# A PE transpose written as a plain matmul by the identity, in an HGRN2 / S5 decoder step on one core

## The chip, the cores and the metric

The kernel runs on one NeuronCore of a Trainium2 chip. The metric is the device time of one execution in microseconds, median over the runs shown. All inputs and outputs are float32 in HBM.

## The reference

Two layers of a decoder trunk are applied to a prompt of 256 tokens and to 8 sample sequences of 8 tokens, 320 tokens of width 1024 in all. Every sub-layer is wrapped in a normalisation that is modulated by a conditioning vector.

```python
for layer in range(DEPTH):                       # DEPTH = 2
    sh1, sc1, g1, sh2, sc2, g2 = _modulation(c, ada_w[layer], ada_b[layer])
    h = _rmsnorm(x, norm_w[layer, 0]) * (1.0 + sc1) + sh1
    if layer % 2 == 0:  m, s_new = _hgrn2_mixer(h, ...)      # gated linear recurrence, 8 heads
    else:               m, xr, xi = _s5_mixer(h, ...)        # complex diagonal scan, then a GLU
    x = x + g1 * m
    h = _rmsnorm(x, norm_w[layer, 1]) * (1.0 + sc2) + sh2
    if layer % 2 == 0:  f = _swiglu(h, ffn_w_in, ffn_w_out)
    else:               f = _moe_swiglu(h, w_router, b_router, moe_w_in, moe_w_out)   # top 2 of 8
    x = x + g2 * f
return _rmsnorm(x, final_norm_w), ...
```

A transpose of a block appears nowhere in this mathematics. The kernel needs it because the matmul engine contracts over partitions: activations are kept with the model dimension on partitions, while inputs, outputs, conditioning rows and gated expert activations come out with tokens or sequences on partitions.

## The kernel before, in words

There is no scheduler. Each engine has its own instruction stream, written out by hand, and the streams meet in semaphores. The stages, in order of time of the profile (rounded):

- 0 to 90 us: the inputs are loaded and turned (`xin` into `xT`, 24 transposes), the S5 constants are made on VectorE (DVE), the first four pairs of modulation blocks are multiplied (`mod_rows`, L493) and turned (`mod_turn`, four transposes of 9 rows each), the S5 rows `ssr` are turned (19 transposes of 32 rows), and a norm is taken (L527).
- 90 to 243 us: the HGRN input projection (L546, L570), with the S5 matrices turned between (32 transposes, the loop over `bexp` and `cexp`).
- 270 to 580 us: the HGRN recurrence, in 22 units of one token tile and one level. The keys are turned first (24 transposes). Twelve more modulation pairs are multiplied and turned between the units.
- 580 to 930 us: output projection (L682), gate and up (L697), down (L722) of the dense SwiGLU, each with plain float32 matmuls.
- 946 to 1230 us: the S5 scan in 16 windows, on DVE and GpSimd (POOL), with eight modulation pairs and then six transposes of the final states (`fin`) on TensorE (PE).
- 1230 to 1376 us: the GLU (L784), the router (L797, L799), 24 transposes of the normalised tokens (`htok`), and the gather of the first expert's tokens (L831).
- 1376 to 2272 us: eight experts. Weights are split into a rounded part and a rest on ScalarE (ACT), DVE and POOL, and each product is three matmuls of type fp32r (L845). An expert has eleven steps. Step s multiplies gate and up (24 matmuls of 256 columns each), turns the gated block of the step before (`turn`, two transposes of 112 rows), and multiplies the down part of the step two before (12 matmuls of 512 columns). After the steps come the gather of the next expert (L831), the scatter (L924) and three transposes of the gates (`turn_gates`).
- 2272 to 2309 us: last residual, norm, 24 transposes of the output, and the store.

All transposes are issued by one helper, `tr`, defined in the TensorE stream at L455 to L457. In it the data block `in_` is the stationary operand (the one that LDWEIGHTS loads) and a slice of the 128x128 identity `ident` streams past it. Every transpose therefore carries line 457 in the profile.

Of the kernel before, what the change touches and what calls it, by code (L numbers as in the profile page):

```python
# [73 lines left out]
def trunk(nc, I, outs, prep):  # L74
    with ExitStack() as ctx:
# [5 lines left out]
        def sem(name):  # L81
            if name not in sems:
                sems[name] = ctx.enter_context(nc.semaphore(name))
            return sems[name]
# [47 lines left out]
        ident = const[:, C_ID:C_ID + P]  # L132
# [321 lines left out]
        def _(pe):  # L454
            def tr(out, in_, k):  # L455

                return pe.transpose(out, in_, ident[0:k, 0:k])  # L457

            def arrived(n, more=0):
                pe.wait_ge(slab_in[n % RING], (n // RING + 1) * 16 + more * 16)  # L460
# [3 lines left out]
            pe.wait_ge(sem("ld_const"), 16)  # L464
            pe.wait_ge(sem("ld_rows"), 80)
            tr(PS[:, 4, 0:49], rowA, 49)
            tr(PS[:, 4, 64:160], rowB, 96).then_inc(sem("vecs_psum"), 1)
            pe.wait_ge(sem("silu_c"), 1)
            for k in range(KT):
                last = tr(PS[:, 5, 16 * k:16 * k + NC], crow[:, k * P:(k + 1) * P], NC)  # L470
# [118 lines left out]
            for u, (i, L) in enumerate(units):  # L589
# [12 lines left out]
                for h in range(H):  # L602
                    kq = ekq[b % 4][:, h, 0:n] if L else None
                    if u in masked:
# [3 lines left out]
                                         stop=True, skip_group_check=True)  # L608
                        continue
                    for s0 in range(0, P, 2 * L):  # L610
                        c = (h % 4) * P + s0 + L
                        last = pe.matmul(PS[s0:s0 + L, h // 4, c:c + L], kq[:, s0:s0 + L], kq[:, s0 + L:s0 + 2 * L],
                                         start=False, stop=(L == 16 and h % 4 == 3), skip_group_check=True)
# [27 lines left out]
                for part in range(H * n // 512):  # L641
# [3 lines left out]
                    for h in range(part * 512 // n, (part + 1) * 512 // n):  # L645
# [3 lines left out]
                                         stop=(i == 0), skip_group_check=True)  # L649
# [3 lines left out]
                        if i == 2:  # L653
                            for b in range(NB):
                                last = pe.matmul(o[:, b * NS:(b + 1) * NS], st0[:, b, h, :],
                                                 hf[:, h, NP + b * NS:NP + (b + 1) * NS],
                                                 start=False, stop=(b == NB - 1), skip_group_check=True)
# [11 lines left out]
            for c in range(5):  # L669
                last = pe.matmul(PS[:, c, :], const[:, C_ONE:C_ONE + P], hbflat[:, c * 512:(c + 1) * 512],  # L670
                                 start=True, stop=True)
# [122 lines left out]
            for i in range(TT):  # L794
                n = TOK[i]
                for k in range(KT):
                    pe.matmul(PS[0:n, 4, 16 * i:16 * i + NE], hT[:, k, i * P:i * P + n], wr[:, k, :],  # L797
                              start=(k == 0), stop=False)
                last = pe.matmul(PS[0:n, 4, 16 * i:16 * i + NE], const[0:1, C_ONE:C_ONE + n], br[:],  # L799
                                 start=False, stop=True)  # L800
# [12 lines left out]
            for i in range(TT):  # L813
                n = TOK[i]
                for m in range(i):
                    pe.matmul(PS[0:n, 5, 16 * i:16 * i + NE], const[:, C_ONE:C_ONE + n], rt[:, 2, m, :],
                              start=(m == 0), stop=False)
                pe.matmul(PS[0:n, 5, 16 * i:16 * i + NE], const[0:n, C_BEFORE:C_BEFORE + n], rt[0:n, 2, i, :],
                          start=(i == 0), stop=True)
            for m in range(TT):  # L820
                last = pe.matmul(PS[:, 5, 64:64 + NE], const[0:TOK[m], C_ONE:C_ONE + P], rt[0:TOK[m], 2, m, :],
                                 start=(m == 0), stop=(m == TT - 1))
# [33 lines left out]
            with pe.Fori(0, n_pass) as ps:  # L856
                with pe.Fori(0, NE) as e:
# [63 lines left out]
                    for dt in range(KT):  # L921
                        if dt >= 2:
                            pe.wait_ge(sem("scatter_read"), it * KT + KT + dt - 1)
                        pe.matmul(PS[:, dt % 2, 0:T], yexp[0:CAP, dt * P:(dt + 1) * P], pickT[0:CAP, :],  # L924
                                  start=True, stop=True).then_inc(sem("scatter_psum"), 1)
# [803 lines left out]
```

## Time and profile before

| | |
|---|---|
| time, median of 3 runs | 2310.93 us (2310.78 to 2311.82) |
| the profiled execution | 2310.93 us, its span 2309.1 us |
| PE busy | 1916.0 us, 83% of the span, 10216 matmul records |
| PE weight loads (PEld) | 1434.2 us, 62% |
| DVE busy | 1221.6 us, 53% |
| ACT busy | 774.5 us, 34% |
| POOL busy | 611.3 us, 26% |
| mean granted TensorE clock | 0.889 of full |
| the chain that ended last | PE 72%, DVE 22%, ACT 3%; line 457 has 2% of it |

The chain is the piece of the profile that matters most here: it follows, from the last instruction backwards, what each piece of work waited for. A piece of work that gets longer moves the end only where it stands on this chain, or where it outgrows the cover of what stands beside it. The share of busy time does not tell this. The granted clock tells at which of its two levels, 2.4 GHz (1.00) or 1.2 GHz (0.50), TensorE ran in a stretch.

### The profile page before, as it was taken

What the parts mean: (1) busy time and instruction counts of PE and PEld (TensorE: products, weight loads), DVE (VectorE), ACT (ScalarE), POOL (GpSimd) and SP (SyncE); (2) the same over time, 40 slices, a digit from 0 to 9 for tenths busy, and PEclk for the clock granted to TensorE, in tenths of its full rate; (3) what the DMA queues carried; (4) which work ended last, traced back from release to release, by engine and by line L of the source; (5) the groups of instructions that cost most, each with busy time, mean ns of one, the idle gap of its engine ahead of it and who ended that gap; (6) DMA issues with size and microseconds to landing.
All of it is one profiled execution on the core that took longest, in us unless ns stands there. A gap on an engine that the chain in (4) does not pass through costs nothing.

```text
span 2309.1 us, 26950 instructions
## 1 busy us (share of the span) xinstructions
PE 1916.0 (83%) x10216; PEld 1434.2 (62%) x10216; DVE 1221.6 (53%) x1486; ACT 774.5 (34%) x813; POOL 611.3 (26%) x308
## 2 busy tenths in 40 slices
PE   4899597764799999455657789999999999999995
PEld 2577373343567767212215579797979797979794
DVE  3300413346300000699992247677777676767775
ACT  1111200011011100111111147575757575757572
POOL 0000202130297000354550003242423232324240
PEclk7899768777899999777668879999999999999998
DMA  5534423320623334121212449898989888898984
GB/s 160 154 113 152 128 73 129 109 91 0 200 91 129 125 100 136 37 73 55 73 55 76 161 151 328 273 327 274 326 281 319 291 310 300 309 300 309 301 309 156
DMA packets 365798, 420.47 MB, mean 182 GB/s; under 512 B 17948, under 2 KB 339757, under 8 KB 365494
## 3 DMA queue, kind: packets, MB, share of 16 engines
q1 hardware_dynamic: 363542, 413.02, 54.3%
q10 hardware_dynamic: 2064, 4.19, 0.7%
q0 software_dynamic: 144, 2.62, 0.3%
q8 instruction: 30, 0.49, 0.1%
q14 instruction: 18, 0.15, 0.0%
HBM read 410.86 MB, written 8.95 MB: 182 GB/s over the span
## 4 chain that ended last, share of the span: by engine, by line
PE 72%; DVE 22%; ACT 3%; issue 2%; DMA 0%; SPq 0%; DVEq 0%; ACTq 0%
PE PS L845 30%; DVE arena L1148 12%; PE PS L697 8%; PE PS L493 5%; PE PS L546 5%; PE PS L722 4%; PE PS L831 3%; PE PS L784 3%; DVE exact L1148 2%; PE PS L570 2%; DVE arena L1429 2%; PE PS L457 2%; DVE hT L1148 2%; PE PS L682 2%; PE PS L924 1%
## 5 line engine op out<-in xcount | busy, mean ns | idle before, releaser
L845 PE MATMUL PS<-exact 128*112 128x256 f32 (+1 forms) x5280 | 770.4, 305 | 26.2 <-DVE exact L1148 24.1
L845 PEld LDWEIGHTS PS<-exact 128*112 128x112 f32 x5280 | 685.2, 175 | 95.2 <-DVE exact L1148 32.0
L1148 DVE TENSOR_TENSOR exact<-arena,exact 128x2048 fp32r<-128x2048 f32 (+1 forms) x162 | 320.8, 1984 | 128.0 <-ACT exact L1087 126.5
L1604 POOL TENSOR_TENSOR arena<-arena 128x512 f32<-128x512 f32 (+4 forms) x154 | 226.8, 1494 | 422.6 <-ACT arena L1056 327.3
L1087 ACT ACTIVATE exact<-arena 128x2048 fp32r<-128x2048 f32 x162 | 309.8, 1913 | 41.6 <-PE PS L845 41.5
L1148 DVE TENSOR_TENSOR arena<-arena 128x128 f32<-128x128 f32 (+7 forms) x399 | 262.5, 710 | 67.7 <-ACT arena L1012 54.6
L1604 POOL TENSOR_TENSOR exact<-arena,exact 128x1024 fp32r<-128x1024 f32 x56 | 192.1, 3436 | 258.4 <-ACT exact L1087 258.4
L1148 DVE TENSOR_TENSOR exact<-ring,exact 128x2048 fp32r<-128x2048 f32 (+1 forms) x104 | 229.9, 2217 | 48.9 <-ACT exact L1087 47.9
L1604 POOL TENSOR_TENSOR exact<-ring,exact 128x1024 fp32r<-128x1024 f32 x32 | 103.8, 3245 | 495.3 <-ACT exact L1087 495.3
L493 PE MATMUL PS<-ring,siluc 128*9 128x256 f32 x768 | 204.9, 432 | 13.8 <-ACT work L969 12.6
L1087 ACT ACTIVATE exact<-ring 128x2048 fp32r<-128x2048 f32 x104 | 198.0, 1912 | 20.5 <-PE PS L845 20.5
L697 PE MATMUL PS<-hT,ring 128*128 128x320 f32 x704 | 192.8, 437 | 12.5 <-DVE hT L1172 12.5
L697 PEld LDWEIGHTS PS<-hT,ring 128*128 128x128 f32 x704 | 135.4, 192 | 69.9 <-DVE hT L1172 13.0
L493 PEld LDWEIGHTS PS<-ring,siluc 128*9 128x9 f32 x768 | 74.8, 101 | 143.2 <-issue 55.3
L1148 DVE TENSOR_TENSOR arena<-arena,PS 112x256 f32<-112x256 f32 (+2 forms) x162 | 78.7, 490 | 99.9 <-PE PS L627 80.8
L750 PE MATMUL PS<-arena 128*32 128x320 f32 x128 | 37.1, 730 | 109.8 <-DVEq L1434 109.8
L1148 DVE TENSOR_TENSOR arena<-work,PS 128x320 f32 x22 | 10.7, 488 | 182.8 <-PE PS L697 182.8
L546 PE MATMUL PS<-hT,ring 128*128 128x320 f32 x384 | 105.5, 438 | 0.0
L722 PE MATMUL PS<-arena,ring 128*128 128x320 f32 x352 | 95.0, 433 | 1.1 <-DVEq L1403 1.1
L546 PEld LDWEIGHTS PS<-hT,ring 128*128 128x128 f32 x384 | 74.2, 193 | 31.1 <-issue 1.4
L750 PEld LDWEIGHTS PS<-arena 128*32 128x32 f32 x128 | 9.0, 156 | 129.0 <-DVEq L1434 118.4
L722 PEld LDWEIGHTS PS<-arena,ring 128*128 128x128 f32 x352 | 66.8, 190 | 29.3 <-issue 1.6
(195 smaller groups left out, 1691.5 us busy)
## 6 DMA issues: line engine op xcount, KB each, us to landing
arena<-in_moe_w_in SPq DMA_DIRECT2D x109, 1024.0 KB, 7.5
ring<-in_moe_w_in SPq DMA_DIRECT2D x75, 1024.0 KB, 9.2
arena<-in_moe_w_out SPq DMA_DIRECT2D x56, 1024.0 KB, 5.1
ring<-in_ada_w SPq DMA_DIRECT2D x48, 1024.0 KB, 5.2
ring<-in_moe_w_out SPq DMA_DIRECT2D x33, 1024.0 KB, 7.4
ring<-in_ffn_w_in SPq DMA_DIRECT2D x22, 1024.0 KB, 6.0
ring<-in_hgrn_w_in SPq DMA_DIRECT2D x16, 1024.0 KB, 5.5
ring<-in_ffn_w_out SPq DMA_DIRECT2D x16, 704.0 KB, 5.5
```

Of the source, the lines that this page charges most:

```text
L457: return pe.transpose(out, in_, ident[0:k, 0:k])
L493: last = pe.matmul(PS[0:NC, bank, half * 256:half * 256 + 256], siluc[:, k, :], ring[:, n % RING, k * 256:k * 256 + 256], start=(k == 0), ...
L546: last = pe.matmul(PS[:, h % 4, 0:T], ring[:, h // 2, k * 256 + (h % 2) * P:k * 256 + (h % 2) * P + P], hT[:, k, :], start=(k == 0), stop= ...
L570: last = pe.matmul(PS[0:TOK[i], g % 4, 0:256], hT[:, k, i * P:i * P + TOK[i]], ring[:, j, k * 256:k * 256 + 256], start=(k == 0), stop=(k ...
L697: last = pe.matmul(PS[:, 2 * (t % 2) + m, 0:T], ring[:, (n + m) % RING, k * 256 + sub * P:k * 256 + sub * P + P], hT[:, k, :], start=(k == ...
L722: last = pe.matmul(PS[:, c, 0:T], ring[:, (n + k // 11) % RING, (k % 11) * P:(k % 11 + 1) * P], mid[:, k, :], start=(k == 0), stop=(k == F ...
L784: last = pe.matmul(PS[:, 2 * sub + m, 0:T], ring[:, (n + m) % RING, k * 256 + sub * P:k * 256 + sub * P + P], hT[:, k, :], start=(k == 0), ...
L831: last = pe.matmul(PS[:, 6 + half, k * P:k * P + CAP], htok[0:TOK[i], i, kk * P:(kk + 1) * P], pick[0:TOK[i], i, :], start=(i == 0), stop= ...
L845: last = pe.matmul(out, a[x], w[y], start=first and m == 0, stop=end and m == 2)
L1087: A(wparts[0][:, j % HRING, :], eslab(j), ACT.Copy).then_inc(sem("rounded"), 1)
L1148: return V.tensor_tensor(out, a, b, op)
L1604: return G.tensor_tensor(out, a, b, op)
```

## The change

The helper now issues an ordinary matmul with the same two operands, where it issued the transpose instruction of the engine. The call sites, the operands, the semaphores and the order of the instructions on all five engines stay as they were; only the kind of the instruction differs. The result is the same block, turned.

```diff
         def _(pe):
             def tr(out, in_, k):
 
-                return pe.transpose(out, in_, ident[0:k, 0:k])
+                return pe.matmul(out, in_, ident[0:k, 0:k], start=True, stop=True)
```

## Rows read from the trace of the kernel before

**Rows 1.** Line 457: engine, operation, tiles, records: duration min/median/max ns, start us, forms.
```profile
L457 PE MATMUL PS<-const,arena x298: 220/260/476, 6.1 to 2273.2; 112*128 112x112 f32 x88, 128*128 128x128 f32 x28, 32*128 32x32 f32 x10, 128*112 128x128 f32 x9
...
L457 PE MATMUL PS<-const,work x96: 196/203/272, 55.5 to 1222.8; 9*128 9x9 f32 x96
...
L457 PE MATMUL PS<-const,hT x72: 420/421/477, 270.1 to 2302.3; 128*128 128x128 f32 x48, 128*64 128x128 f32 x24
```
**Rows 2.** Costliest groups, the gate and up matmuls: records, busy us, mean ns.
```profile
L697 PE MATMUL PS<-hT,ring 128*128 128x320 f32 x704 | 192.8, 437 | 12.5 <-DVE hT L1172 12.5
```
**Rows 3.** Chain of waits, plain float32 matmuls: start us, us, engine, line, records.
```profile
307.63 3.51 PE PS L655 x16
...
394.41 3.78 PE PS L607 x16
```
**Rows 4.** Chain of waits in an expert: one turn, one step, the gather.
```profile
1643.39 0.20 PE PS L457 x2
1643.59 8.44 PE PS L845 x60
...
1689.54 8.06 PE PS L831 x48
```
**Rows 5.** Chain of waits, transposes on it outside the expert steps.
```profile
90.00 1.12 PE PS L457 x4
...
196.45 3.67 PE PS L457 x32
...
270.06 5.73 PE PS L457 x24
...
293.51 0.36 PE PS L457 x4
...
504.15 0.34 PE PS L457 x4
...
1222.51 0.54 PE PS L457 x4
...
1223.33 1.48 PE PS L457 x6
...
1331.91 5.33 PE PS L457 x24
...
2297.35 5.40 PE PS L457 x24
```
**Rows 6.** Timeline of the first stage: start, us, work, in brackets idle before and releaser.
```profile
35.34 1.29 PE L457 MATMUL PS<-const,arena 64*128 64x64 f32 x8 [21.88 <-DVE xT L1245]
...
56.24 7.08 PE L493 MATMUL PS<-ring,siluc 128*9 128x256 f32 x32 [0.33 <-ACT work L969]
...
72.45 1.35 PE L457 MATMUL PS<-const,arena 32*128 32x32 f32 x19 [0.29 <-DVE mod L1148]
73.97 6.27 PE L527 MATMUL PS<-hT,const 128*128 128x320 f32 x16 [0.16 <-ACT hT L951]
```
**Rows 7.** Timeline at the start of the fourth expert, TensorE.
```profile
1714.53 3.08 PE L845 MATMUL PS<-exact 128*112 128x256 f32 x24 [1.29 <-DVE exact L1148]
...
1722.22 3.06 PE L845 MATMUL PS<-exact 128*112 128x256 f32 x24 [1.15 <-DVE exact L1148]
```
**Rows 8.** Stretches: us; busy (records) PE, PEld, DVE, ACT, POOL; clock, DMA, GB/s.
```profile
245.20:270.00 24.80, 0.00 (x0) 0.00 (x0) 18.86 (x14) 13.23 (x10) 10.16 (x5) 0.50 0.59 165
270.00:275.80 5.80, 5.71 (x24) 4.06 (x24) 3.46 (x6) 0.00 (x0) 4.91 (x5) 0.50 0.00 0
276.00:286.00 10.00, 8.69 (x59) 4.48 (x60) 2.52 (x6) 0.53 (x2) 2.07 (x2) 1.00 0.55 174
...
1337.60:1340.80 3.20, 1.74 (x16) 1.57 (x15) 1.19 (x8) 3.17 (x4) 0.00 (x0) 1.00 0.00 0
...
2303.30:2306.00 2.70, 0.00 (x0) 0.00 (x0) 0.15 (x1) 0.00 (x0) 0.00 (x0) 0.98 0.60 238
```
**Rows 9.** Timeline of a scan window with a modulation turn, GpSimd.
```profile
995.59 8.99 POOL L1604 TENSOR_TENSOR arena<-arena 128x512 f32<-128x512 f32 x6 [7.67 <-ACT arena L1056]
```

## The prediction, made before the changed kernel ran

> **What bounds the kernel now.** I read the chain of waits first, in order of time, since it alone says which transposes can move the end. Then I read line 457 by itself for how many transposes there are and of what shape, the timelines around those on the chain, and the granted clock of the stretches they stand in. TensorE carries most of the chain. In the expert loop the reader is to see that the chain is an unbroken alternation: sixty L845 matmuls in 8.44 us, two transposes in 0.20 us, sixty again [rows 4]. There is no wait in it, so each nanosecond added to a transpose there is a nanosecond of the kernel. Outside the loop the chain runs through nine single groups of transposes and one kind of group that stands on it ten times [rows 5, 6].
>
> **How a transpose and a plain matmul differ in the trace.** Line 457 has 298 + 96 + 72 = 466 records [rows 1], and the code calls `tr` 466 times (2 + 8 + 24 + 96 + 19 + 4 + 32 + 24 + 6 + 24 + 27 + 176 + 24): one record each. L697 has 704 records [rows 2] for 22 tiles x 2 x 8 = 352 calls: a plain float32 matmul is two records. How far apart records lie tells what each costs. Twenty-four transposes of 128 columns at the half clock take 5.73 us [rows 5], with some 0.35 us of waits in it, so 0.22 us each; at 1.2 GHz that is 256 cycles, two per column. Sixteen records of the plain L607 (128 columns, half clock) take 3.78 us, 0.23 us each with their wait [rows 3]. So a plain record streams as long as a whole transpose, and there are two of them: for 128 columns the cost doubles.
>
> For short ones it more than doubles. L655 moves only 8 columns and still takes 3.51 us for 16 records, 0.219 each [rows 3]: loading 128 columns of plain float32 weights is the floor, 0.11 us at full clock. Transposes do not have this floor: 19 of 32 rows, also with 128 weight columns, take 1.35 us, 0.07 each at full clock [rows 6], and four of 9 rows 0.34 with their tail [rows 5]. I take 0.11 us (0.22 at half clock) for each plain record, whatever its columns. Bounds: below, 0.10 for 112 columns (what two transposes in 0.20 us show) and 0.06 for the small ones, if the load is not slower after all; above, 0.17, the mean record of L831 with the same 112 moving columns (48 in 8.06 us) [rows 4], where a third of the records has 64 rows and may not hide its weight load.
>
> **Part by part,** against the profiled execution, 2310.93 us, which is the median of the runs shown (span 2309.1, 1.8 lie around it).
>
> Expert steps. A turn is two transposes, 0.20 us; it becomes four records, 0.44: +0.245. Of eleven turns an expert, the first two are followed by a wait of 1.29 and 1.15 us for DVE [rows 7] and cost nothing; if that cover were gone they would add 16 x 0.245 = 3.9. Nine turns x 8 experts x 0.245 = 17.6 us. Behind a turn wait ACT's rounding copy and DVE's rest, for a down product that comes 24 matmuls later, so nothing new comes late. The gates, three transposes an expert, run while DVE adds the last scatter block, which the next expert's first product waits for; four tenths more outgrow that a little: I take 0.1 an expert, 0.8 in all (up to 3 if nothing hides them).
>
> Start, 35 us. Eight transposes of 64 rows at half clock in 1.29 us [rows 6], then DVE copies, then the modulation. Sixteen records of 0.22 make 3.5: +2.2.
>
> 55 to 74 us. Two modulation turns ride in the 0.7 us in which PE waits for ACT (its bare idle is 0.33 [rows 6]); eight records of 0.11 take 0.9: +0.2 each. Two more, and 19 of 32 rows, stand ahead of the norm, where 0.16 us is free [rows 6]: (38 - 12) x 0.11 = 2.85 for the 19, 0.65 for each turn: +4.0. Together +4.4.
>
> 90 us: four at half clock [rows 5], +0.85. 196 us: 32 at full clock in 3.67 [rows 5]; 32 more records: +3.5. The four-bank ring with DVE's copies doesn't come in, as PE gets slower.
>
> HGRN units: twelve turns of four, ten on the chain, from 293.51 to 504.15 [rows 5], 0.34 each; eight records and the same tail make 0.98: +0.65, so +6.5. The two left out are followed by a wait for DVE.
>
> Scan: seven of its eight turns lie under DVE's work, and POOL, which waits for what PE issues behind the turn, starts at 995.59 and is done at 1004.58 [rows 9], some 3.6 us ahead of DVE's next scan; 1.3 us more at half clock is covered. The eighth and the six of the final states are on the chain, 0.54 and 1.48 [rows 5]: 4 + 6 = 10 transposes at half clock become 20 records: +2.55.
>
> Three groups of 24 at half clock (270, 1332 and 2297 us), 5.73, 5.33 and 5.40 us [rows 5]. Forty-eight records at 0.213 would add 5.1 each. But the clock was 0.50 until 275.8 and 1.00 from 276.0 on, and at 1.00 from 1337.6 and 2303.3 on [rows 8]: it rose just as each group was over. The doubled group reaches past that moment, with some 21 records left, which then take 0.11. So +2.5, +2.7, +2.9; 5.1 each is the upper end.
>
> What the engine did before the clock rose at 276 was 24 transposes and nothing else, after more than 24 us of rest [rows 8]; they count as work for the clock here. The Trainium skill ("TensorE: Matmul & The Clock Gate", Part 4) says that the full clock does not engage for transposes, as they do not count as busy in the same way; by that, plain matmuls would bring the clock up where transposes did not. The trace disagrees, and the sum stands without it; as a rival it is below.
>
> Sum: 17.6 + 0.8 + 2.2 + 4.4 + 0.85 + 3.5 + 6.5 + 2.55 + 8.1 = 46.5 us. 2310.9 + 46.5 = 2357.4, forecast 2357, 2.0% slower. Lower end of the known bounds: turns at 0.10 a record, +0.20 x 72 = 14.4 (3 less), small ones at 0.06 (6.5 less): 37. Upper end: turns at 0.17, +0.48 x 72 = 35 (17 more), the three groups all at half clock (7 more): 71.
>
> **The rivals.**
>
> 1. The work added keeps the clock up elsewhere. For it: in the HGRN units plain work stands on the chain at the half level. Eight rows like that of L655 would give back 1.75 each, 14, six like L607's 1.9 each, 11 [rows 3], five norms of 6.3 us, partly at half clock, 2 each, 10 (one is in rows 6): 35 at most. Against: most of these stand several microseconds from any transpose. A third of it, 12 back: 2345.
>
> 2. The other side, not slower: all 35 come back and the new records cost the low end, 37 - 35 = +2, 2313, no measurable change. It decides from the point where every half-clock stretch of L655 and L607 in the HGRN units goes at full clock; the modulation turns, 0.65 us more in some 20, are little for that.
>
> 3. The weight load of 112 rows doesn't overlap, 0.17 a record: 46.5 + 17 = 2375 with some of the half-clock excess. For it: L831's mean. Against: L831 mixes rows of 128 and 64, a turn has 112 throughout.
>
> 4. Four times the cost. Worked out on the chain's own rows: three times more of 72 x 0.20 = 14.4 alone is 43, and of the 35 us of the other groups on the chain some 100: 2450. The records speak against it, since L607's plain 128 columns cost two transposes, not four. The Trainium skill ("TensorE: Matmul & The Clock Gate", Terms) calls the transpose mode 4x faster for float32.
>
> 5. The helper issued plain matmuls all along, and nothing changes: 2311. One record for each call, where every plain float32 line has two, speaks against it.
>
> **How the numbers follow.** Forecast 0.70; rival 1 0.11; rival 3 0.13; rival 4 0.02; rivals 2 and 5 0.02 each. The range, 2341 to 2376, goes down to two thirds of the sum, which takes in rival 1 and most of the low bounds, and up to rival 3. Beyond 0.2% (4.6 us), which is what a measurement can tell: slower 0.96, same 0.03 (rivals 2 and 5), faster 0.01.
>
> **What would show it.** Line 457 with 932 records; in the expert loop chain pieces of four records at 0.40 to 0.48 us where two took 0.20, and the sixty of L845 still 8.44; the loop from first to last turn 18 us longer; 32 transposes at 196 us in 7.2; a modulation turn in the HGRN units near 1.0; the groups of 24 near 8.2, at half clock first and full clock then; the scan as long as now. Turns of 0.6 or more speak for rival 3, of 0.8 for rival 4; L655 rows at 1.8 for rivals 1 and 2. The forecast is wrong if the waits of 1.2 us at an expert's start vanish, since the first turns then cost too.

## The result and the profile of the changed kernel

The changed kernel takes 2364.78 us (median of 4 runs, 2363.24 to 2364.99) against 2311.38 us for the kernel before in the same comparison. The ratio is 1.0223, 95% interval 1.0208 to 1.0238: 53.4 us slower by the medians. (The ratio takes in three more runs of the changed kernel, down to 2359.38 us; by it the cost is 51.5 us, and its interval leaves some 3.5 us on either side.) The forecast was 2357 us, 46.5 us more than before, with a range of 2341 to 2376. The direction and the doubled record held; 7 us were missing: one term of the sum was mis-sized, and one stage was not in it. The span grew from 2309.1 to 2361.8 us, 52.7 us, and this is what the stages below are counted in.

The page of the profile, its first lines and the chain by line:

```profile
span 2361.8 us, 27880 instructions
PE 1991.8 (84%) x10680; PEld 1510.2 (64%) x10682; DVE 1209.0 (51%) x1486; ACT 775.6 (33%) x813; POOL 608.9 (26%) x308
...
PE PS L845 29%; DVE arena L1148 11%; PE PS L697 8%; PE PS L493 5%; PE PS L546 4%; PE PS L457 4%; PE PS L722 4%; PE PS L831 3%; PE PS L784 3%; DVE exact L1148 2%; PE PS L570 2%; DVE arena L1429 2%; DVE hT L1148 2%; PE PS L682 2%; PE PS L527 1%
```

TensorE has 10680 matmul records where it had 10216, so 464 more; 466 were expected (a few records can be missing from a trace). Line 457 has gone from 2% of the chain to 4%. Line 457 by itself, beside [rows 1]; the columns are those of that group:

```profile
L457 PE MATMUL PS<-const,arena x596: 258/275/583, 5.7 to 2323.2; 112*128 112x112 f32 x117, 128*128 128x128 f32 x39, 32*128 32x32 f32 x13, 128*112 128x128 f32 x12
...
L457 PE MATMUL PS<-const,work x192: 243/252/379, 56.6 to 1248.7; 9*128 9x9 f32 x192
...
L457 PE MATMUL PS<-const,hT x144: 272/275/583, 284.5 to 2355.1; 128*128 128x128 f32 x96, 128*64 128x128 f32 x48
```

596 + 192 + 144 = 932, twice 466. The median duration of a record changed little in the first group (260 to 275 ns), though four such records on the chain take 0.43 us, 0.11 each: one record's duration overlaps the next one's, so only their number and their spacing tell the cost. (In the third group the median even fell, 421 to 275 ns, as half of its records now met the full clock.) The spacing is seen in the chain of waits (start us, us, engine, line, records), where these rows answer to [rows 4] and [rows 5]:

```profile
35.39 3.69 PE PS L457 x16
...
75.32 8.31 PE PS L457 x38
83.63 6.98 PE PS L527 x16
...
100.37 2.07 PE PS L457 x8
...
207.45 7.14 PE PS L457 x64
...
284.52 8.32 PE PS L457 x48
...
310.56 1.00 PE PS L457 x8
...
527.10 0.98 PE PS L457 x8
...
1247.22 1.82 PE PS L457 x8
...
1249.31 3.52 PE PS L457 x12
...
1359.72 8.29 PE PS L457 x48
...
1447.29 0.43 PE PS L457 x4
1447.72 8.46 PE PS L845 x60
...
2347.96 7.47 PE PS L457 x48
```

The same piece of the chain has a start in both traces, so the difference of the starts tells how much has been added up to there, and two neighbours tell where. Worked out so from the two chains (the first column is the stage, rounded to a tenth):

| stretch | added, us | forecast |
|---|---|---|
| x transposes up to the first modulation matmul | 1.8 | 2.2 |
| modulation turns and S5 rows, up to the first norm | 7.9 | 4.4 |
| the first norm itself | 0.7 | 0 |
| four transposes of x0 | 0.95 | 0.85 |
| 32 transposes of the S5 matrices | 3.5 | 3.5 |
| keys, 24 transposes | 2.6 | 2.5 |
| HGRN units up to the output projection | 4.2 | 6.5 |
| output projection, second norm, up to gate and up | 5.1 | 0 |
| everything else up to the end of the scan | -2.0 | 0 |
| last turn and final states | 3.2 | 2.55 |
| tokens, 24 transposes | 3.0 | 2.7 |
| first gather and gates; the expert loop | 18.8 | 18.4 |
| last norm | 1.0 | 0 |
| output, 24 transposes | 2.1 | 2.9 |

They sum to 52.8, the span's 52.7 but for rounding. Against the forecast the stages missed by some 12 us upwards and 5.5 downwards, so the total is nearer than its parts are, and that nearness is in part luck.

Each figure here is of one execution. The traces of the experiments tell which of them stay: the output projection took 36.1 to 36.3 us in six of the eleven chains read and 37.80 in the other five (below), while the last norm took anything from 6.05 to 7.65 us, in kernels with and without the change, so its 1.0 us is chance.

### The profile page after: what moved, and what is told of

It reads as the page before. It is cut to its first block, busy times and chain, and to the rows that moved or that the text cites. A ratio compares the mean times of both kernels' runs of the same rounds, so it can differ in the third digit from the quotient of the medians.

```text
span 2361.8 us, 27880 instructions
## 1 busy us (share of the span) xinstructions
PE 1991.8 (84%) x10680; PEld 1510.2 (64%) x10682; DVE 1209.0 (51%) x1486; ACT 775.6 (33%) x813; POOL 608.9 (26%) x308
## 4 chain that ended last, share of the span: by engine, by line
PE 73%; DVE 21%; ACT 3%; issue 2%; DMA 0%; SPq 0%; DVEq 0%; ACTq 0%
PE PS L845 29%; DVE arena L1148 11%; PE PS L697 8%; PE PS L493 5%; PE PS L546 4%; PE PS L457 4%; PE PS L722 4%; PE PS L831 3%; PE PS L784 3%; DVE exact L1148 2%; PE PS L570 2%; DVE arena L1429 2%; DVE hT L1148 2%; PE PS L682 2%; PE PS L527 1%
## 5 line engine op out<-in xcount | busy, mean ns | idle before, releaser
L845 PE MATMUL PS<-exact 128*112 128x256 f32 (+1 forms) x5280 | 774.4, 306 | 19.9 <-DVE exact L1148 19.9
L845 PEld LDWEIGHTS PS<-exact 128*112 128x112 f32 x5280 | 686.9, 175 | 87.8 <-DVE exact L1148 27.7
L1148 DVE TENSOR_TENSOR exact<-arena,exact 128x2048 fp32r<-128x2048 f32 (+1 forms) x162 | 310.9, 1923 | 140.8 <-ACT exact L1087 140.1
L1148 DVE TENSOR_TENSOR exact<-ring,exact 128x2048 fp32r<-128x2048 f32 (+1 forms) x104 | 224.9, 2169 | 56.5 <-ACT exact L1087 56.5
L493 PE MATMUL PS<-ring,siluc 128*9 128x256 f32 x768 | 210.7, 441 | 12.5 <-ACT work L969 12.0
L493 PEld LDWEIGHTS PS<-ring,siluc 128*9 128x9 f32 x768 | 76.2, 102 | 146.4 <-issue 62.8
L457 PE MATMUL PS<-const,arena 112*128 112x112 f32 (+6 forms) x596 | 96.5, 299 | 35.7 <-DVE xT L1245 19.7
L457 PEld LDWEIGHTS PS<-const,arena 112*128 112x128 f32 (+6 forms) x596 | 88.2, 215 | 41.7 <-DVE xT L1245 19.9
```

What stands on the lines that cost most here:

```text
L457: return pe.matmul(out, in_, ident[0:k, 0:k], start=True, stop=True)
L493: last = pe.matmul(PS[0:NC, bank, half * 256:half * 256 + 256], siluc[:, k, :], ring[:, n % RING, k * 256:k * 256 + 256], start=(k == 0), ...
L845: last = pe.matmul(out, a[x], w[y], start=first and m == 0, stop=end and m == 2)
L1148: return V.tensor_tensor(out, a, b, op)
```

## The experiments

In most of them the helper is split, so that some call sites transpose and others multiply. Cuts in the code are marked by `...`. Where a second helper was added, line numbers move by three: L460 is then the other form, L848 the L845 of the kernel before. Differences are against the kernel before as timed beside each.

**Do the parts add up?** Only the turns of the expert steps changed:

```diff
+            def plain(out, in_, k):
+                return pe.matmul(out, in_, ident[0:k, 0:k], start=True, stop=True)
...
-                            last = tr(PS[:, 2 + s % 2, c * CAP:(c + 1) * CAP], egated[...], CAP)
+                            last = plain(PS[:, 2 + s % 2, c * CAP:(c + 1) * CAP], egated[...], CAP)
```

> Only the 176 transposes of the expert steps (turn) are plain matmuls, the other 290 stay transposes. Theory A (a plain matmul is two records, four records a pair at 0.43 us in place of 0.20, on the chain 72 times): 72 x 0.235 = 16.9 us, and the 1.5 to 2 us more that the loop showed with everything changed come from the turns too: 2311 + 18.5 = 2329.5 us, L457 with 642 records. Rival B (a part of the loop's growth came from the gates or from the loop starting at another phase of the ACT/DVE chain): 2328 or less. Rival C (the turns delay ACT and DVE as well, so their price is above their own length once nothing ahead is late): 2335 or more.

Measured: 2327.07 us, 2309.39 before, +17.7 (ratio 1.0077, 1.0060 to 1.0094). The counterpart puts these turns back to transposes in the changed kernel:

> The change with only the 176 transposes of the expert steps put back. If the parts simply add (theory A), the saving is the 18.5 us of the loop: 2364.8 - 18.5 = 2346.3 us. If the stages ahead of the loop and the loop share a cover, so that the parts overlap (rival B), this kernel and the one with only the turns changed add up to more or less than the whole by over 3 us: below 2343 or above 2350.

Measured: 2345.04 us, +35.65 (ratio 1.0149, 1.0132 to 1.0167). 17.7 + 35.65 = 53.35, the whole is 53.4. Each interval leaves some 4 us on either side, so the exact match is luck, and by time alone a shared cover of a few us would not show. By time alone, +17.7 cannot tell theory A from rival B; the trace can, since the gates are untouched in this kernel. The loop's cost is the length of its turns: the chain of the kernel with only the turns changed reads

```profile
1502.73 0.43 PE PS L460 x4
1503.16 8.46 PE PS L848 x60
```

where two transposes took 0.20 [rows 4]. 72 turns on the chain x 0.235 = 16.9; sixty L845 take 8.46 instead of 8.44 or 8.45, some 0.015 x 72 = 1.1 more. The chain's own sum is steadier: from the first turn on it to the next gather an expert takes 72.07 us before and 74.34 here, in each of the eight, and 8 x 2.27 = 18.2. The changed kernel has the same 74.34, and with its turns put back it has 72.07 to 72.09: the loop and the rest share no cover. The two first turns of an expert cost nothing, as forecast. In the changed kernel's timeline of the fourth expert (start, us, work, idle before in brackets) the waits that [rows 7] show have shrunk and are still there:

```profile
1742.03 5.90 PE L845 MATMUL PS<-exact 128*112 128x256 f32 x48
...
1752.53 3.10 PE L845 MATMUL PS<-exact 128*112 128x256 f32 x24 [0.73 <-DVE exact L1148]
...
1760.23 3.06 PE L845 MATMUL PS<-exact 128*112 128x256 f32 x24 [0.35 <-DVE exact L1148]
1763.57 5.84 PE L845 MATMUL PS<-exact 128*112 128x512 f32 x36 [0.28 <-DVE exact L1148]
```

From 1742.03 to 1763.57 are 21.54 us. The same stretch was 21.51 us in the kernel before:

```profile
1704.05 9.00 PE L845 MATMUL PS<-exact 128*112 128x256 f32 x72 [0.24 <-DVE arena L1148]
...
1725.56 5.84 PE L845 MATMUL PS<-exact 128*112 128x512 f32 x36 [0.28 <-DVE exact L1148]
```

**Is a plain matmul just two transposes?** Each transpose of a turn is issued twice:

```diff
-                        for c in range(2):
+                        for c in (0, 0, 1, 1):
```

> The kernel before, with each transpose of the expert steps issued twice in a row (176 more transposes, same result). It asks whether the cost of a plain matmul is just that of a second record. Theory A: a plain float32 pass streams like a transpose (99 ns for 112 columns), so four transposes cost 0.40 us, +0.20 x 72 = 14.4 us and up to 1.5 for the covered ones: 2325.5 to 2327.5 us; the 3 us that are left to the plain form are its slower weight load (0.109 a record, not 0.099). Rival (the plain form has a cost of its own, such as a switch of mode to and from the rounded matmuls around it): four transposes cost clearly less than four plain records, 2322 or less.

Measured: 2324.58 us, +15.2 (ratio 1.0065, 1.0048 to 1.0082). Its chain:

```profile
1506.82 0.39 PE PS L457 x4
1507.20 8.46 PE PS L845 x60
```

Four transposes 0.39, four plain records 0.43, two transposes 0.20. The stretch from the first turn on the chain to the next gather takes 73.87 us here, so of the loop's 18.2 us 14.4 are the second record and 3.8 belong to the plain form. Its weight loads are longer in the traces (line 457, the group with 112 rows: a median of 192 ns in the changed kernel, 141 before), which fits; no run separates it. Sixty L845 take 8.46 or 8.45 here too, so the 0.015 belong to a longer turn, not to the plain form. The time alone (+11 to +19 by its interval) would hardly have ruled out the rival's 11 or less.

**The short ones alone,** the 96 modulation turns (9 rows) and the 19 S5 rows (32 rows):

> Only the short transposes, 96 of the modulation turns (9 rows) and 19 of the S5 rows (32 rows), are plain matmuls. The forecast's terms for them are 4.4 + 6.5 + 1.3 = 12.2 us. The comparison of the two traces gives 7.9 in the first stage, of which some 1 is the x transposes, 0.7 in the norm, 10 x 0.64 in the HGRN units less 2 for a clock that happened to be higher, 1.3 in the scan. Theory A (half clock in the S5 rows adds 4): 2311 + 15 = 2326 us. Rival (only the count of records, at full clock): 2323 or less.

Measured: 2326.6 us, +16.5 (ratio 1.0066, 1.0049 to 1.0083), near the 15 of theory A and 4 above the forecast's 12.2. The interval (some 11 to 19 us) holds both; its trace decides. The S5 rows take the same 8.31 us as in the changed kernel, and a turn on the chain 0.98 us against 0.34, as forecast. And further on its chain stand the output projection, the second norm and DVE's scalings of the changed kernel:

```profile
592.55 37.80 PE PS L685 x128
633.73 7.55 PE PS L530 x16
648.90 7.11 DVE hT L1175 x8
```

36.27, 6.28 and 5.2 to 5.5 us are what the five kernels show that leave the modulation turns as transposes; 37.80, 7.55 and 7.1 are in five of the six that have them plain. So the 5 us of that stage are no chance of one execution: they come with the short ones. This is where the forecast was short.

The parts now add up once more: 17.7 and 16.5 and, below, 9.5 for the groups of 24, and by the chain 8.3 for what was not changed alone (x 1.8, x0 0.95, S5 matrices 3.5, final states 2.0), 52 in all.

**The S5 rows put back,** with all others plain:

> The change with only the 19 transposes of the S5 rows (32 rows each) put back. In the changed kernel they took 8.31 us at the half clock, in the kernel before 1.35 us at the full clock. Theory A (the clock falls during the run of short plain records and these then pay twice): the saving is 7 us and up to 0.7 of the norm behind them: 2364.8 - 7.3 = 2357.5 us, the group back at 1.35 us. Rival B (the clock had already fallen because of the 16 records of the two modulation turns ahead, so it is low for the transposes as well): they take 2 to 2.4 us, saving 6: 2358.8. Rival C (the forecast's 2.85 us was right and the rest is phase): 2362.

Measured: 2356.8 us, 2309.39 before, +47.4 (ratio 1.0207, 1.0190 to 1.0224), so 6.0 less than the whole change by the medians, and 8.5 less between the two profiled executions. The group and the norm behind it in its chain (the norm's line is L530 here):

```profile
74.38 1.35 PE PS L460 x19
75.73 6.21 PE PS L530 x16
```

The group is back at the full clock's 1.35 us. But in this profiled execution the clock fell at 76.6 us, in the changed kernel's at 74.9, and the group ends at 75.7. That separates the two theories only in part: with 19 short records it was through before the fall.

**Why was the clock low there?** The first idea was that 32 moving columns are too few. So the 19 plain matmuls were made to stream all 128 columns of the identity:

```diff
+            def wide(out, in_, k):
+                return pe.matmul(out, in_, ident[0:k, 0:P], start=True, stop=True)
...
-                last = tr(PS[:, 4 + m // 10, (m % 10) * GP:(m % 10) * GP + GP], ssr[:, 16 + m, :], GP)
+                last = wide(PS[:, 4 + m // 10, (m % 10) * GP:(m % 10) * GP + P], ssr[:, 16 + m, :], GP)
```

> The change, with the 19 plain matmuls of the S5 rows streaming all 128 columns of the identity instead of 32 (the extra columns are zeros that the next one overwrites, the result is the same). Theory A (the clock falls because these records move few columns, though the engine is never idle, and a record of 128 columns costs no more than one of 32, since the weight load is its floor): the clock stays up, 38 records take 4.2 us in place of 8.3, the norm behind them up to 1 us less: 2360 us. Rival B (the clock falls there for another reason, such as the pause of 0.3 us or the modulation turns of 9 columns ahead): 38 records at half clock, 8.3 us as before, 2364.8 us. Rival C (streaming and weight load of 32 rows do not overlap): above 2366.

Measured: 2362.82 us, 2310.06 before, +52.8 (ratio 1.0225, 1.0208 to 1.0242): the interval holds the changed kernel's 1.0223, and at its lower end theory A's saving too. The trace decides, against theory A. Two stretches of this kernel, the modulation turns and the group (columns as in [rows 8]):

```profile
71.00:74.60 3.60, 3.22 (x23) 2.14 (x20) 0.20 (x1) 2.02 (x2) 0.00 (x0) 1.00 0.92 235
75.40:83.80 8.40, 8.40 (x39) 8.18 (x39) 0.00 (x0) 1.28 (x1) 0.00 (x0) 0.50 0.85 272
```

The clock falls at 74.7, before the group begins at 75.3, after turns of 9 rows with pauses between. Yet it also stays at half for all 8.4 us, with TensorE never idle and 128 columns moving. The changed kernel's 48 records of 128 rows at 284.5, which began at half clock too, had it at full after 5.4 us. Besides what stood before them, what differs is the 32 rows.

**Which records hold the clock?** Sixty plain matmuls of the identity were put into an idle stretch of the kernel before, right behind full-size work, in three shapes (result unused, nothing on the chain):

```diff
+            pe.wait_ge(sem("mats_turned"), 8)
+            for _ in range(60):                    # (R, C) = (128, 128), (32, 128), (128, 8)
+                pe.matmul(PS[:, 7, 0:C], ident[0:R, :], ident[0:R, 0:C], start=True, stop=True)
             pe.wait_ge(sem("kend_ready"), 1)
```

> The kernel before, with 60 plain float32 matmuls of the identity (128 rows, 128 weight columns, 128 moving columns; result unused) put into TensorE's idle stretch behind the input projection, at 243 us, where the clock is at its full level when they begin. It asks which records hold the clock up. Theory D (the clock follows how much of the array works, rows and columns, not how busy the engine looks): the clock stays full through the 120 records, 13.4 us. Rival E (any matmul will do, as long as the engine has no gap): the same here, and in the two runs beside it. Nothing is on the chain, so the time is 2311 us unless the clock of the keys' transposes behind changes it by 1 to 3.

> As the run before it, with 32 rows of the identity (32 rows, 128 weight columns, 128 moving columns): what the S5 rows did when they streamed 128 columns. Theory D: the clock falls to half within the run though TensorE has no gap, and the 120 records take over 20 us, up to 26. Rival E: it stays full, 13.4 us.

> As the two before it, with 128 rows and only 8 moving columns, as the matmuls of L655 have. Theory D: the clock falls to half within the run, each record 0.21 us from there. Rival E: it stays full, 13.4 us. If only rows counted, this one would stay full and the one of 32 rows fall.

Measured, one run each: 2307.74, 2310.58 and 2307.95 us, beside 2307.95 to 2311.81 of the kernel before. Two stretches each, both within the run of fillers. 128 rows, 128 columns:

```profile
243.00:248.00 5.00, 5.00 (x48) 5.00 (x47) 0.20 (x1) 4.95 (x4) 0.00 (x0) 1.00 1.04 298
250.00:252.00 2.00, 2.00 (x20) 2.00 (x19) 1.97 (x3) 0.00 (x0) 0.00 (x0) 1.00 1.06 289
```

32 rows, 128 columns:

```profile
243.00:248.00 5.00, 5.00 (x47) 5.00 (x47) 0.00 (x0) 4.50 (x3) 0.00 (x0) 1.00 0.76 215
250.00:252.00 2.00, 2.00 (x12) 2.00 (x11) 1.22 (x1) 1.98 (x2) 0.00 (x0) 0.50 1.06 289
```

128 rows, 8 columns:

```profile
243.00:248.00 5.00, 5.00 (x25) 5.00 (x25) 0.00 (x1) 4.95 (x4) 0.00 (x0) 0.50 1.06 299
250.00:252.00 2.00, 2.00 (x11) 2.00 (x11) 1.97 (x3) 0.00 (x0) 0.00 (x0) 0.50 1.05 289
```

TensorE is busy 5.00 of 5.00 and 2.00 of 2.00 us in all six. With full blocks the clock is 1.00 to their end at 253.1 us. With 32 rows it falls at 248.3, 5.9 us into the run, with 8 columns at 242.2, 2.4 us into it, and in both it is still 0.50 when the fillers end at 263. Rival E is out, and for these three shapes it went as theory D said. The moment of a fall is of one execution each; that the clock stayed down for some 15 and 20 us of unbroken work is the firmer part. "Columns" are the moving ones here. The modulation products L493 load only 9 weight columns and move 256. In the kernel before they fill most of this stretch, and its clock is 1.00:

```profile
43.80:74.40 30.60, 28.43 (x152) 12.88 (x151) 1.34 (x6) 5.04 (x6) 0.00 (x0) 1.00 0.90 225
```

**Is it the place on the chain?** The 19 matmuls moved behind the eight of the first norm, where TensorE waits for ACT and DVE, and DVE's two copies behind the norm:

```diff
                 last.then_inc(sem("sum_psum"), 1)
+                if norms[0] == 1:
+                    pe.wait_ge(sem("ssm_rows"), 1)
+                    for m in range(19):
+                        last = tr(PS[:, 4 + m // 10, ...], ssr[:, 16 + m, :], GP)
+                    last.then_inc(sem("ssm_psum"), 1)
                 pe.wait_ge(sem("h_ready"), norms[0])
```

> The change, with the 19 plain matmuls of the S5 rows moved behind the eight matmuls of the first norm on TensorE, into its wait of some 10 us for ACT and DVE, and DVE's two copies of them behind the norm. If the place on the chain is what makes them cost (theory A), the whole 8.3 us goes, and the norm, no longer behind a run of short records, takes 4.3 to 6.3 us in place of 7.0: 2364.8 - 8.3 - 1.5 = 2355 us (2353 to 2357). Rival (they are needed early by something else, or delay the x0 turns through the half clock): 2359 or more.

Measured: 2352.95 us (2349.16 to 2357.34), +42.9 (ratio 1.0191, 1.0174 to 1.0209), 10.5 less than the whole change by the medians. The profiled execution is the fastest of the four, 14.5 us under the changed kernel's: 8.3 for the group, 2.4 for the norm, which takes 4.56 us at full clock, and the rest in the output projection, norm and scalings (36.1, 6.28 and 5.49 us). The group itself now runs at full clock (the norm is L523 here):

```profile
75.42 4.54 PE L523 MATMUL PS<-hT,const 128*128 128x320 f32 x16 [0.60 <-ACT hT L952]
79.89 4.42 PE L457 MATMUL PS<-const,arena 32*128 32x32 f32 x38
```

Only the 8.3 us are shown to come from the move. The norm can run at full clock by chance: in the kernel with only the expert turns changed, whose first stage is that of the kernel before, the clock fell no sooner than 81.7 us:

```profile
72.46 4.57 PE L530 MATMUL PS<-hT,const 128*128 128x320 f32 x16 [0.15 <-ACT hT L954]
```

> The kernel before with the same move (19 transposes of the S5 rows behind the first norm's matmuls). On the chain only 0.16 us or less is directly behind them; the norm could start that much earlier, and take 4.3 us in place of 6.3 if the clock no longer falls before it. Theory A (short records let the clock fall): 1 to 2.5 us faster, 2309 us against 2311. Rival (the two modulation turns of 9 columns are enough to let it fall): no change.

Measured, the same move in the kernel before: 2310.35 us, ratio 1.0000 (0.9990 to 1.0009). No gain. Its norm took 6.25 us, and the clock fell at 74.4 without the S5 rows ahead of it. So the move gives back a part of what the change cost, and does not beat the kernel before.

**The three groups of 24 alone:**

> Only the three groups of 24 (keys at 270 us, tokens at 1332 us, output at 2297 us) are plain matmuls. Theory A (the doubled group runs at half clock until the clock rises, and its rest at full clock): 8.3 us in place of 5.3 to 5.7 each, the last a little less: 2.6 + 3.0 + 2.1 = +7.7 us, 2318 us. Rival (the rise was luck, the whole group can stay at half clock): up to 5.1 each, +15, 2325 us.

Measured: 2319.44 us, 2309.95 before, +9.5 (ratio 1.0043, 1.0027 to 1.0060). The groups take 8.33, 8.32 and 8.64 us in its trace. 2.6 + 3.0 + 3.2 = 8.8; the rival's 15 is out.

## Why the prediction was right in kind, and 7 us short

*Two records in place of one, and the expert turns.* Right: 932 records, 0.43 us for a turn against 0.44 forecast; 18.2 us for the turns by the chain against 17.6, some 0.7 for the gates against 0.8. The cover of the first two turns held.

*Four transposes of x0 and 32 of the S5 matrices.* 0.95 and 3.5 us against 0.85 and 3.5. Right.

*The three groups of 24.* 2.6, 3.0 and 2.1 against 2.5, 2.7 and 2.9. The clock rose within the group, as the term had it. For the keys, stretches of the changed kernel, beside [rows 8]:

```profile
284.50:289.70 5.20, 5.18 (x24) 5.18 (x25) 1.38 (x2) 0.00 (x0) 4.87 (x5) 0.50 0.00 0
289.90:292.80 2.90, 2.90 (x25) 2.56 (x24) 2.07 (x3) 0.00 (x0) 0.00 (x0) 0.99 0.00 0
```

In the kernel before the clock had risen behind 24 transposes, 5.8 us after they began, and in this one it rises amid 48 plain records, 5.4 us after they began. The statement of the Trainium skill ("TensorE: Matmul & The Clock Gate", Part 4) that transposes do not bring the full clock about does not agree with these float32 traces; full-size transposes did.

*Modulation turns and S5 rows.* This is the term that was mis-sized: 7.9 us against 4.4, and 0.7 more in the norm. The step that failed was to price 38 records of 32 rows at 0.11 us, the full clock, because the 19 transposes had run at it. At full clock the price is right (38 in 4.42 us where they were moved behind the norm's matmuls), but in their place they took 0.219 us each, 8.31 in all. The trace shows them at half:

```profile
71.00:74.60 3.60, 3.22 (x22) 2.10 (x20) 0.20 (x1) 1.92 (x2) 0.00 (x0) 1.00 1.06 289
75.40:83.60 8.20, 8.20 (x39) 8.13 (x39) 0.00 (x0) 1.38 (x2) 0.00 (x0) 0.50 0.77 250
```

The kernel before lost its clock at nearly the same time (74.5 us in it, 74.9 here):

```profile
74.60:77.90 3.30, 3.30 (x7) 2.02 (x6) 0.34 (x2) 0.61 (x1) 0.00 (x0) 0.50 1.00 319
```

Its S5 rows were through at 73.8 [rows 6]; here they began at 75.3, and the clock did not come back while they ran. The moment of the fall is not fixed. In the four kernels whose first stage is that of the kernel before it came at 72.8, 74.5, 76.0 and 81.7 us, with the S5 rows through before it, or all but their last 0.2 us; in the four that have the rows plain and in place it came 0.3 to 0.7 us ahead of them each time. That the longer turns pushed them past the fall fits all eight; why it falls when it does, no run here shows. The hint stood beside the rows that the forecast used. L655, 128 rows and 8 columns, runs at 0.219 us a record [rows 3], and the stretch of the kernel before that it fills reads

```profile
307.60:340.00 32.40, 32.40 (x144) 31.39 (x144) 0.00 (x0) 0.00 (x0) 0.00 (x0) 0.50 0.00 1
```

TensorE is never idle and the clock never rises. The forecast took L655's weight load from it, not its clock.

*HGRN units.* 0.98 to 1.00 us a turn against 0.98 forecast, so +0.64 ten times; but the stage grew by 4.2 instead of 6.5. Some L607 and L664 groups of the changed kernel lay at full clock where they had been at half, 2.04 us for 16 records of L607 at 544 us in its chain against 3.77 at 521 us before. That is rival 1 in a small part, 2 us of the 12 it was priced at, in one execution of each; that the added work did it was not tested.

*Output projection, norm, gate.* The sum put this stage at nothing; it grew by 5.1 us, the largest single miss. Of this 1.5 and 1.3 are the projection and the norm with more of their time at half clock (37.80 us against 36.27, 7.55 against 6.28 in the chains). 1.9 are DVE's eight scalings L1172 ahead of gate and up. In the changed kernel's timeline they stand beside POOL's tables:

```profile
656.09 3.39 POOL L1604 TENSOR_TENSOR arena<-arena,sT 128x256 f32<-128x256 f32 x4
657.51 7.10 DVE L1172 TENSOR_SCALAR hT<-hT,scale_a,mod 128x256 f32<-128x256 f32 x8
659.56 1.51 POOL L1604 TENSOR_TENSOR arena<-arena 128x256 f32<-128x256 f32 x2
661.15 4.44 POOL L1604 TENSOR_TENSOR arena<-arena,sT 128x512 f32<-128x512 f32 x4
```

In the kernel before they took 5.17 us beside POOL at 633 us, and where POOL is idle, in its first norm:

```profile
87.28 2.67 DVE L1172 TENSOR_SCALAR hT<-hT,scale_a,mod 128x256 f32<-128x256 f32 x8
```

DVE's scaling is slower where POOL works beside it. DVE comes here 24 us later than before and POOL only 22, so they overlap in another place. That is read from the traces and was not tested apart. That the 5 us come with the short turns the experiments show; by which path, none does. -2.0 us elsewhere stand against it.

*x transposes, final states, last norm.* 1.8, 3.2 and 1.0 against 2.2, 2.55 and 0: small misses on both sides. The norms' are the clock again, and the last norm's is chance.

*The rivals.* Rival 3 is out: no turn took over 0.43 us on the chain. Rival 4 is out: a turn of two blocks cost 2.2 times, full blocks 1.95 times (7.14 against 3.67 for 32), the modulation turns 2.9 times. The Trainium skill's "4x faster for FP32" ("TensorE: Matmul & The Clock Gate", Terms) is not what these records show: at equal clock the most is 3.3 times, for the 19 S5 rows (4.42 us in the moved group against 1.35). In their old place their 6.2 times (8.31 against 1.35) has a clock level in it. Rivals 2 and 5 are out with the result.

## What to carry to other kernels

Use the engine's transpose for float32 blocks: the plain matmul by the identity is two records instead of one, twice the price of a full block and three times that of a block of a few rows, and it is paid wherever TensorE carries the chain. When TensorE work is made longer, price what it delays at the clock it will meet, not at the clock it had: look for the moment at which the clock falls and ask what gets pushed past it. A thin group (few rows or few columns) is best put into a wait of TensorE: moved there, the 19 matmuls gave back their 8.3 us here, and some 10 by the medians. And when a sum of stages comes out near, look at the stages: here misses of 12 and 5.5 us cancelled in part, and only traces of several kernels told a lasting shift from the chance of one execution.

## What the runs showed of the hardware that was not expected

- With TensorE busy without a gap, the clock still fell. In three runs of fillers, 128 x 128 stayed at 1.00, 32 rows x 128 columns fell to 0.50 after 5.9 us, 128 rows x 8 columns after 2.4 us, one run each.
- Behind an idle stretch of 24.8 us, 24 float32 transposes of 128 rows and 128 columns and nothing else came before a rise of the clock, 5.8 us after they began; with 48 plain records in their place it rose after 5.4 us.
- A transpose record cost less than a plain float32 record of the same block: 0.07 us for 32 rows against 0.12 (19 in 1.35 us, 38 in 4.42), both with 128 weight columns at full clock, and 0.39 against 0.43 us for four records of 112 rows.
- The moment at which the clock fell in the first stage lay anywhere from 72.8 to 81.7 us in four kernels that run the same code there.
- DVE's scaling of 256 columns took 0.33 us alone and 0.65 to 0.89 us beside POOL's float32 work.
